# Token loads amid the first modulation tiles, column sums with stationary weights, condition rows spread on chip

**Profiler page.** How to read it: one execution, slowest core, us unless ns; L and a number is a source line. 1 busy time by engine, 2 the same in 40 slices (tenths; PEclk the granted TensorE clock), 3 DMA queues, 4 the chain that set the end, 5 groups by cost and what they waited for, 6 DMA issues and landing times.

```text
span 2611.8 us, 40256 instructions
## 1 busy us (share of the span) xinstructions
PE 2523.0 (97%) x14986; PEld 2317.2 (89%) x14986; DVE 1945.8 (75%) x3234; ACT 1146.7 (44%) x2124; POOL 784.1 (30%) x614
## 2 busy tenths in 40 slices
PE   7999999999988999999999999999999899999998
PEld 4999999988877899999999899999987787899997
DVE  5888788766488488888756888887567596877776
ACT  4533433443476362433344634333444474544443
POOL 1222121224177231222132312221223285333332
PEclk8999999999999999999999999999999999999999
DMA  6344445214430124444312244443123331133332
GB/s 242 101 146 140 131 129 158 73 60 149 106 90 1 57 85 134 130 138 145 113 61 72 83 141 130 129 146 113 61 65 134 98 78 42 60 102 98 101 104 83
DMA packets 132002, 276.17 MB, mean 106 GB/s; under 512 B 15584, under 2 KB 35296, under 8 KB 130528
## 3 DMA queue, kind: packets, MB, share of 16 engines
q1 hardware_dynamic: 131808, 273.60, 33.8%
HBM read 260.43 MB, written 13.11 MB: 105 GB/s over the span
## 4 chain that ended last, share of the span: by engine, by line
PE 81%; DVE 10%; issue 3%; ACT 3%; DMA 2%; SPq 1%; POOL 0%; ACTq 0%; DVEq 0%; POOLq 0%
PE ring L1831 39%; PE ring L1935 21%; PE ring L1946 15%; DVE wlo L1426 2%; DVE ptl L1251 1%; DVE neg_max L1228 1%; PE row L1767 1%; ACT pth L1090 1%; PE row L1752 1%; PE ring L1787 1%; DMA q<-qk_parts 1%; DVE xl L1538 1%; DVE rstd L1261 1%; DVE prob L1241 1%; DMA ada_early<-w_turned 1%
## 5 line engine op out<-in xcount | busy, mean ns | idle before, releaser
L1426 DVE TENSOR_TENSOR wlo<-raw,whi 128x512 fp32r<-128x512 f32 (+2 forms) x672 | 505.2, 762 | 280.7 <-ACT whi L948 280.1
L948 ACT ACTIVATE whi<-raw 128x512 fp32r<-128x512 f32 (+2 forms) x672 | 399.6, 606 | 374.2 <-PE ring L1935 229.6
L1831 PE MATMUL ring<-xh,whi 128*128 128x384 f32 (+1 forms) x1280 | 412.2, 322 | 1.8 <-DVE rstd L1405 1.5
L1831 PE MATMUL ring<-xl,whi 128*128 128x384 f32 (+1 forms) x1280 | 411.7, 322 | 0.0
L1831 PE MATMUL ring<-xh,wlo 128*128 128x384 f32 (+1 forms) x1280 | 411.5, 322 | 0.0
L1831 PE MATMUL ring<-th,whi 128*128 128x384 f32 (+1 forms) x960 | 313.7, 327 | 13.6 <-issue 6.2
L1831 PE MATMUL ring<-th,wlo 128*128 128x384 f32 (+1 forms) x960 | 312.4, 325 | 0.0
L1831 PE MATMUL ring<-tl,whi 128*128 128x384 f32 (+1 forms) x960 | 312.1, 325 | 0.0
L635 POOL TENSOR_TENSOR raw<-raw,s_two 128x512 f32<-128x512 f32 x80 | 116.8, 1460 | 622.5 <-DVE wlo L1426 579.4
L1433 DVE SCALAR_TENSOR_TENSOR ada_junk<-ada_tile,row 128x1024 bf16<-128x1024 f32 x256 | 301.3, 1214 | 0.0
L621 POOL TENSOR_TENSOR s_one<-raw 128x512 f32<-128x512 f32 x80 | 106.6, 1333 | 555.9 <-DMA raw<-w_gu 447.1
(11 more groups left out here) (221 smaller groups left out, 5492.4 us busy)
## 6 DMA issues: line engine op xcount, KB each, us to landing
raw<-w_gu SPq DMA_DIRECT2D x352, 256.0 KB, 3.0
ada_tile<-w_turned SPq DMA_DIRECT2D x130, 512.0 KB, 3.7
raw<-w_down SPq DMA_DIRECT2D x96, 256.0 KB, 3.5
raw<-w_down SPq DMA_DIRECT2D x64, 192.0 KB, 2.6
raw<-w_in SPq DMA_DIRECT2D x48, 256.0 KB, 3.4
raw<-w_down SPq DMA_DIRECT2D x64, 128.0 KB, 2.1
raw<-w_out SPq DMA_DIRECT2D x32, 256.0 KB, 8.4
ada_first<-w_first SPq DMA_DIRECT2D x4, 1536.0 KB, 13.3
```

Source lines behind the costliest of these rows:

```text
L948: act.activation(weights(q, 0, cols)[0], src[:, 0:cols], ACT.Copy).then_inc(whi_ready, 1)
L1426: dve.tensor_tensor(w_l, src[:, 0:cols], w_h.bitcast(F32), ALU.subtract).then_inc(wlo_ready, 1)
L1831: last = pe.matmul(out, w, x, start=(start and k == 0 and m == 0), stop=(k == HALF - 1 and m == 2), skip_group_check=not start)
```

**Old kernel.**

| what | value |
|---|---|
| time, median of 2 runs | 2611.11 us (2610.24 to 2611.99) |
| the profiled execution's own time | 2613.57 us |
| its span | 2611.8 us, 40256 instructions |
| PE busy | 2523.0 us (97%) |
| DVE busy | 1945.8 us (75%) |
| ACT busy | 1146.7 us (44%) |
| POOL busy | 784.1 us (30%) |
| HBM read | 260.43 MB |
| mean granted TensorE clock | 0.991 of full speed |

**Reference program.**

```python
def rms_norm(x, g):
    return x * lax.rsqrt(jnp.mean(x * x, axis=-1, keepdims=True) + NORM_EPS) * g

def modulate(x, shift, scale):
    return x * (1 + scale) + shift

def trunk_layer(h, hc, c, c_ctx, p, ...):
    mod = (silu(c) @ p['w_ada'] + p['b_ada'])[:, None, :]
    mod_c = silu(c_ctx) @ p['w_ada'] + p['b_ada']
    s1, sc1, g1, s2, sc2, g2, s3, sc3, g3 = jnp.split(mod, N_MOD, axis=-1)
    h = h + 0.5 * g1 * swiglu(modulate(rms_norm(h, p['g_ffn1']), s1, sc1), ...)
    hc = hc + 0.5 * g1c * swiglu(modulate(rms_norm(hc, p['g_ffn1']), s1c, sc1c), ...)
    ...
```

**Modification.** TensorE now makes ten tiles, in five units of two, with 128x128 weight blocks stationary and the two condition columns moving, so that the sums come out as columns; the rows, ScalarE's copies of them and the turns are gone. VectorE makes six tiles instead of four. The condition row is loaded once, on one partition (8 KB in place of 1 MB), TensorE spreads it over the partitions with a product with ones, and ScalarE applies silu from PSUM. The latent tokens are loaded after three units and two of VectorE's tiles. Their squares, sum and inverse root come before the last modulation tiles. ScalarE's squares of the context tokens move from ahead of the first `xh` to between `xh` 1 to 4.

```diff
-ADA_COLS = 384
-FIRST_UNITS = 4
-UC = ADA_COLS // P
+FIRST_UNITS = 5
+UC = 2
 FIRST_TILES = FIRST_UNITS * UC
+UNIT_ORDER = (4, 0, 1, 2, 3)
 EARLY = 2 * KD - FIRST_TILES
...
@@ loads
+            sp.dma_start(c_row[:], c_rows[0:1]).then_inc(c_row_loaded, 16)
...
-            load_first(0)
-            sp.dma_start(cond_row[:], c_rows).then_inc(rows_loaded, 16)
+            load_first(UNIT_ORDER[0])
             load_ada(FIRST_TILES)
-            load_first(1)
+            load_first(UNIT_ORDER[1])
+            load_first(UNIT_ORDER[2])
             load_ada(FIRST_TILES + 1)
+            for i in range(HALF):
+                load_x(i)
+            sp.dma_start(bias_ada[:], b_ada).then_inc(bias_loaded, 16)
+            load_early(FIRST_TILES + 2)
+            load_first(UNIT_ORDER[3])
+            load_early(FIRST_TILES + 3)
             for dst, src in ((gain, gains), (gain_final, g_final), (qkg, qk_gain), (sinks, sink), (chan, dft_chan)):
                 sp.dma_start(dst[:], src).then_inc(more_loaded, 16)
-            load_first(2)
-            load_early(FIRST_TILES + 2)
-            load_first(3)
-            load_early(FIRST_TILES + 3)
-            for i in range(HALF):
-                sp.dma_start(h[:, 2 * i:2 * i + 2, 0:SEQ], x_t[:, 2 * i:2 * i + 2]).then_inc(x_loaded[i], 16)
+            load_early(FIRST_TILES + 4)
+            load_first(UNIT_ORDER[4])
+            load_early(FIRST_TILES + 5)
             load_w(0, 2)
             sp.dma_start(h[:, :, SEQ:TOK], ctx_t).then_inc(ctx_loaded, 16)
...
@@ ScalarE, the norm
                 std(n, width, 0)
                 if n == 0:
-                    act.wait_ge(ctx_loaded, 16)
-                    for d in range(KD):
-                        square_ctx(d)
+                    split_hi(0, 2)
...
                         act.activation(xh[:, d, a:b], t1, ACT.Identity, bias=modv[:, c, col:col + 1]).then_inc(mod_done, 1)
+                        if n == 0 and p == 0 and 1 <= d <= HALF:
+                            if d == 1:
+                                act.wait_ge(ctx_loaded, 16)
+                            square_ctx(2 * d - 2)
+                            square_ctx(2 * d - 1)
...
@@ VectorE, the start
             for i in range(FIRST_TILES, FIRST_TILES + 2):
                 dve.wait_ge(ada_loaded[i % 2], 16)
                 ada_columns(i, ada_tile[:, i % 2], cond_row, ada_junk_first)
-            for i in range(FIRST_TILES + 2, FIRST_TILES + EARLY):
-                dve.wait_ge(early_loaded[i % 2], 16)
-                ada_columns(i, ada_early[:, i % 2], cond_row, ada_junk_first)
-            ada_bias(FIRST_TILES, FIRST_TILES + EARLY)
             for d in range(KD - 1):
                 sum_first(d)
+            early_columns(FIRST_TILES + 2)
+            dve.wait_ge(consts_ready, CONSTS)
+            widen_first(0, TOK)
+            for i in range(FIRST_TILES + 3, FIRST_TILES + EARLY):
+                early_columns(i)
+            dve.wait_ge(bias_loaded, 16)
+            ada_bias(FIRST_TILES, FIRST_TILES + EARLY)
...
-            split_lo(0, 2)
             norm(0, TOK, 0, 0)
...
@@ TensorE, the start
+            def first_unit(u):
+
+                pe.wait_ge(ada_first_loaded[u], 16)
                 for m in range(UC):
                     o = 2 * (UC * u + m)
-                    last = pe.transpose(ring[1][:, o:o + 2], ada_rows[:, u % 2, m * P:(m + 1) * P], ident[0:2, 0:2])
-                last.then_inc(first_turned, 1)
...
+                    for k in range(KD):
+                        last = pe.matmul(ring[1][:, o:o + 2], ada_first[u][:, m, k], scond[:, :, k], start=(k == 0), stop=(k == KD - 1))
+                last.then_inc(first_summed, 1)
+
+            pe.wait_ge(consts_ready, CONSTS)
+            pe.wait_ge(c_row_loaded, 16)
+            for c in range(2):
+                for a in range(0, D_MODEL, SEQ):
+                    last = pe.matmul(cond_wide[:, c, a:a + SEQ], ones[0:1, :], c_row[:, c, a:a + SEQ], start=True, stop=True)
+            last.then_inc(c_spread, 1)
+            pe.wait_ge(cond_ready, 1)
+            for u in UNIT_ORDER[0:3]:
+                first_unit(u)
             sum_chunks(0, TOK, 0)
+            first_unit(UNIT_ORDER[3])
             spread_rstd(0, TOK, 0)
+            first_unit(UNIT_ORDER[4])
```

More of the change, by code:

```diff
@@ L230, in build @@
         h = sb("h", [P, KD, TOK])
+        xh_at = at[0]
         xh = sb("xh", [P, KD, TOK], F32R)
@@ L278, in build @@
         cond_row = sb("cond_row", [P, 2, D_MODEL], F32, work + 75776)
+        c_row = sb("c_row", [1, 2, D_MODEL], F32, xh_at)
         m1 = sb("m1", [P, half], F32, work + 83968)
@@ L285, in build @@
         assert room >= 92160, room
-        ada_first = [sb(f"ada_first{i}", [P, KD, ADA_COLS], F32, work + 12288 * i) for i in range(4)]
-        ada_early = sb("ada_early", [P, 2, D_MODEL], F32, work + 49152)
+        ada_first = [sb(f"ada_first{i}", [P, UC, KD, P], F32, work + 8192 * i) for i in range(FIRST_UNITS)]
+        ada_early = sb("ada_early", [P, 4, D_MODEL], F32, work + 40960)
         sq_lat = sb("sq_lat", [P, 2, SEQ], F32, work + 57344)
@@ L291, in build @@
         ada_junk = sb("ada_junk", [P, 2, D_MODEL], BF16, work + 75776)
-        ada_rows = sb("ada_rows", [2, 2, ADA_COLS], F32, work + 83968)
         sq_ctx = sb("sq_ctx", [P, KD, CTX], F32, work)
@@ L340, in build @@
         cond_ready, qkg_ready = sem("cond_ready"), sem("qkg_ready")
-        ada_first_loaded = [sem(f"ada_first_loaded{i}") for i in range(4)]
+        ada_first_loaded = [sem(f"ada_first_loaded{i}") for i in range(FIRST_UNITS)]
         ada_loaded = [sem("ada_loaded_even"), sem("ada_loaded_odd")]
-        early_loaded = [sem("early_loaded_even"), sem("early_loaded_odd")]
+        early_loaded = [sem(f"early_loaded{i}") for i in range(4)]
+        c_row_loaded, c_spread, bias_loaded = sem("c_row_loaded"), sem("c_spread"), sem("bias_loaded")
         rows_loaded, rows_ready = sem("rows_loaded"), sem("rows_ready")
@@ L346, in build @@
         ada_biased, first_ready = sem("ada_biased"), sem("first_ready")
-        ada_row_mm, ada_row_read, first_turned = sem("ada_row_mm"), sem("ada_row_read"), sem("first_turned")
+        first_summed = sem("first_summed")
         gate_ready = sem("gate_ready")
@@ L478, in _ @@
             sp.dma_start(cond[:], c_cols).then_inc(const_loaded, 16)
-            sp.dma_start(bias_ada[:], b_ada).then_inc(const_loaded, 16)
+            sp.dma_start(c_row[:], c_rows[0:1]).then_inc(c_row_loaded, 16)
             def source(kind, *at):
@@ L507, in load_early, with load_x @@
             def load_early(i):
-                sp.dma_start(ada_early[:, i % 2], w_turned[i - FIRST_TILES]).then_inc(early_loaded[i % 2], 16)
+                e = i - FIRST_TILES - 2
+                sp.dma_start(ada_early[:, e], w_turned[i - FIRST_TILES]).then_inc(early_loaded[e], 16)
             def load_first(u):
                 sp.dma_start(ada_first[u][:], w_first[u]).then_inc(ada_first_loaded[u], 16)
-            load_first(0)
-            sp.dma_start(cond_row[:], c_rows).then_inc(rows_loaded, 16)
+            def load_x(i):
+                sp.dma_start(h[:, 2 * i:2 * i + 2, 0:SEQ], x_t[:, 2 * i:2 * i + 2]).then_inc(x_loaded[i], 16)
+            load_first(UNIT_ORDER[0])
             load_ada(FIRST_TILES)
-            load_first(1)
+            load_first(UNIT_ORDER[1])
+            load_first(UNIT_ORDER[2])
             load_ada(FIRST_TILES + 1)
+            for i in range(HALF):
[4 more added lines that the diff above has]
+            load_early(FIRST_TILES + 3)
             for dst, src in ((gain, gains), (gain_final, g_final), (qkg, qk_gain), (sinks, sink), (chan, dft_chan)):
                 sp.dma_start(dst[:], src).then_inc(more_loaded, 16)
-            load_first(2)
-            load_early(FIRST_TILES + 2)
-            load_first(3)
-            load_early(FIRST_TILES + 3)
-            for i in range(HALF):
-                sp.dma_start(h[:, 2 * i:2 * i + 2, 0:SEQ], x_t[:, 2 * i:2 * i + 2]).then_inc(x_loaded[i], 16)
+            load_early(FIRST_TILES + 4)
+            load_first(UNIT_ORDER[4])
+            load_early(FIRST_TILES + 5)
             load_w(0, 2)
@@ L926, in act_ffn @@
                 if i == PLAIN and n in plan.first_ada:
-                    widen_rows((0, 2, 3).index(n) + 2)
+                    widen_rows((0, 2, 3).index(n) + 1)
         @block.scalar
@@ L1028, in _ @@
             act.preload_act_table(ACT.Silu)
-            act.wait_ge(const_loaded, 16 * 2)
+            act.wait_ge(const_loaded, 16)
             act.activation(scond[:], cond[:], ACT.Silu).then_inc(cond_ready, 1)
-            act.wait_ge(rows_loaded, 16)
-            act.activation(cond_row[:], cond_row[:], ACT.Silu).then_inc(rows_ready, 1)
+            act.wait_ge(c_spread, 1)
+            for c in range(2):
+                last = act.activation(cond_row[:, c], cond_wide[:, c], ACT.Silu)
+            last.then_inc(rows_ready, 1)
             act.preload_act_table(ACT.Sqrt)
```

(36 more changed lines are left out.)

**After the run.** The edit cost 0.6% of the run time.

The kernel after takes 2626.26 us (median of 9 runs, 2621.49 to 2630.72) against 2610.4 us (median of 8) for the kernel before on the same chip: ratio 1.006, interval 1.005 to 1.0071. It is 16 us slower, within 2% and outside my range. The profiled execution has a span of 2627.2 us against 2611.8.

What follows compares the result with a forecast made beforehand. Loading was taken to bound the start: 6.4 us gained at the first modulated tile, some given back through the context squares' 2.55 us and the context root some 2.2 us late, net about 4.2 us: 2607 us, range 2602 to 2611.

Steps and rivals of the forecast that it cites:

- the last turned tile: At the start, all that is left behind the loads: landing at 29.5 to 30 us, after about 10.3 MB.
- The start: First 65 us: token sum, root and spread hide under loading; first modulated tile near 34.4 instead of 40.79, 6.4 us gained.
- The price of the moved context squares: In the first products: TensorE waits for their sum before the fourth k tile; context root some 2.2 us late.
- The spread on chip: In the start's loading: counted only as 1 MB of condition rows less ahead of the last turned tile.
- The rival I named: First products: narrow products idle TensorE, half clock costs 5 us more; 2612 with late context root; over 2% slower given 0.005.

**Why the prediction was wrong.**

**The main cause: TensorE's ten modulation tiles ran at 1.2 GHz and became the chain.** The kernel after took 2626.26 us against 2610.4. I had written that behind the loads only the last turned tile is left, and had put no price on TensorE's new products. They are 160 matmul records, each behind a 128x128 float32 weight load, at 0.214 us each: 34 us, on top of 7.19 us for the spread of the condition rows, 3.4 us for the token sums and 1.0 us for the spread of the root, without a gap from 3.16 to 48.7 us, while the loads, which the prediction thought binding, no longer stood in the chain of work that ended last. With the same weight loads and 96 columns streamed instead of 2, the records fell to about 0.11 us from about 15 us on and the kernel took 2612.48 us (ratio to before 1.0004, 0.9995 to 1.0014); with the condition stationary and the weights streamed it took 2612.99 us. Either edit brings back some 13 to 14 of the 16 us. That is the failed step: the sum took the last load and VectorE's work behind it as all that is left, put TensorE's products at nothing, and the size of the term left out hung on the clock.

**How the profile tells it.** The granted clock is printed as 1.00 for the whole stretch, and TensorE as busy in all of every window from 10 to 48 us. The level must be read from the spacing of equal records: in the kernel before, a record with the same load took 0.11 us while TensorE was at 2.4 GHz (two records in 0.22 us, at 35.5 us) and 0.22 after it fell to 1.2 GHz (0.44, at 37.2 us, where the granted clock is printed as 0.50). In the kernel before TensorE streamed 384 columns a record from 8.1 us on, and the records went from 0.64 to 0.32 us apart at about 12 us; in the kernel after it streamed 2 columns a record from 10.35 on and the records never came closer. The first products after it were at 1.2 GHz as well, up to 67.7 us; the kernel before had left that level at 53.0, its first products having started 9.5 us earlier.

The Trainium skill, page "TensorE: Matmul & The Clock Gate", section "Part 1: The HAM clock gate (the "warmup" mystery)", says that the gate follows how busy TensorE has been recently. By that rule alone, with TensorE busy all the time, the tiles would have run at the upper level for most of their time, some 17 us instead of 34 (an estimate: 160 records at 0.107 us). The trace does not agree, since with a busy share of 1.00 from 10 to 48 us the records stayed at 0.214 us. The measurement decides: here the profile's busy share did not tell the level. The same page of the Trainium skill, section "LDWEIGHTS (loading the stationary operand)", has a load take its columns divided by 1.2, in ns, which for 128 is an estimate of 107 ns; the float32 records agree with it at the upper level (0.107 to 0.11 us) and take twice that at the lower one.

**The start was oversold even with the clock back.** I had the first modulated tile near 34.4 us. In the kernel with 96 columns it was begun at 38.17. Two things were off. I had the last turned tile land at 29.5 to 30 us; it landed at 32.1 (issued at 19.36 in the kernel after, 12.7 us to landing; the same 32.1 with 96 columns). And I missed a wait: ScalarE scales the query gains, for which it waits for five constants, before it takes the root of the tokens. With 96 columns the last of them landed at 27.4 us, 2.3 us after TensorE had the sums; VectorE stood still for 3.6 us and had three of its six tiles (6.9 us) still to do after it. I had counted one tile behind the loads. VectorE began its last tile at 33.64, 1.5 us after it had landed. So 2.1 us of the miss are the later landing and 1.5 the wait. The lead of the first product was 2.8 us, not 6.4.

**The price of the moved context squares was right in kind and too small.** I said that TensorE would wait for their sum before the fourth k tile and that the context root would come 2.2 us late against the shifted work. TensorE waited 3.2 us in the kernel after, the root came 3.4 us late by that measure (63.07 against 50.10, with the first product at 53.03 against 43.48), and with the squares back ahead of the first tiles the context stage began 5.0 us sooner in the trace (63.9 instead of 68.9 us). The squares come two at a time behind the tiles, and GpSimd adds them at 0.7 us and more each, so the sum is ready only after the last pair, at 60.8 us. The wait also goes with a longer stay at the lower level: 14.7 us from the first product on, against 9.5 in the kernel before and 8.5 with the squares put back. In the times that edit alone gave 2623.8 us, against 2626.26, with overlapping intervals.

**The spread on chip.** I named it only as bytes saved. It holds TensorE for 7.19 us, and with the rows loaded instead TensorE began its tiles at 6.69 us and not at 10.35; that kernel took 2618.92 us, 7 less than with the spread. With TensorE and not the loads binding the start, the 1 MB saved bought nothing. In the kernel with 96 columns the rows were not tried loaded.

**The rival I named had the right engine and a wrong place.** I had the narrow products leave TensorE idler, with its clock back later, at a cost of 5 us in the first products behind. The engine was not idle in them at all, and the low level cost most inside the narrow products: 34 us against 17 at the upper level. The clock did come back later behind the first product too (14.7 us after it, against 9.5), as the rival has it, but there TensorE had stood idle for other reasons: 4.3 us for the first tile and 3.2 us for the context sum. That its figure, 2612 us, is what the change gives once its tiles run at the upper level is luck: it was summed from other terms.

**What stays open.** With 96 columns streamed and the context squares back ahead of the first tiles, the context stage began 3.6 us ahead of the kernel before, yet it took 2611.12 us against 2610.18. The last stage took 364.5 us against 355.9 in one profile each, of which some 5 us go with more time at the lower level (6.8 us lost against 1.7). Loading the condition rows saved 7 us in the times and 3.6 at the first product.

Such stretches come back all along every trace, a different number of them in each. From 100 us to the last root they add up, as (1 - granted clock) x time, to an estimated 12.0 us in the kernel before, 11.9 in the kernel after, 8.5 with 96 columns, 11.9 with the orientation undone, 5.1 with the context squares put back, 6.8 with the condition rows loaded and 11.9 with 96 columns and the squares together. Against the kernel after, the profile with the rows loaded took 6.6 us less from its first context tile to its last root, and 5.1 of that goes with this difference. Whether the edits cause it or it is chance, one profile each does not show. The spread of runs of these kernels, up to 9 us, is as large as these remainders.

**What to carry to other kernels.**

Price every matmul that a change adds, at both levels of the clock, from records of the same shape; here a product of few columns behind a 128-column float32 load cost two records, each 0.11 us at 2.4 GHz and 0.21 at 1.2. Do not take the level at the start of a kernel from the granted clock or from the busy share: read it from how far apart equal records are. When work is moved out of the shadow of the loads, follow each engine's queue in order, as ScalarE's wait for an unrelated constant held up the root in the kernel with 96 columns.

**What the runs showed of the hardware that was not expected.**

- TensorE was busy without a gap from 10 to 48.7 us and stayed at 1.2 GHz with 2 columns streamed a load; with 96 columns it went to 2.4 GHz at about 15 us.
- Before those tiles TensorE had streamed 512 columns a record for 7.19 us, from a single partition (the spread of the condition rows, 0.90 us a record), in the kernel after as in the one with 96 columns, and the record spacing behind it was that of 1.2 GHz in both. In the kernel before it streamed 384 columns a record from 128 partitions and the spacing halved at about 12 us. Which of the differences counts was not tried.
- Streaming 96 columns instead of 2 cost nothing that the windows show: before the level rose, 11 records fit in 2 us in both kernels.
- In the kernel with 96 columns the level fell again around 25 us, right after the 1.9 us of token sums with one column a load, though records of 96 columns followed at once: the windows show 0.82, then 0.50 until 32 us. In the kernel that also had the context squares back the same token sums stood at 23.0 to 24.9 us, and the granted clock stayed at 1.00 until 38 us. With one profile each, what made the difference is not shown.

The windows of the kernel with 96 columns, 24 to 34 us:

```profile
24.00:26.00 2.00, 1.95 (x15) 1.87 (x14) 0.43 (x2) 0.00 (x0) 0.00 (x0) 0.82 1.10 382
26.00:28.00 2.00, 2.00 (x11) 2.00 (x11) 0.00 (x0) 0.45 (x3) 0.00 (x0) 0.50 1.03 429
...
32.00:34.00 2.00, 2.00 (x19) 2.00 (x19) 2.00 (x5) 1.21 (x2) 0.00 (x0) 0.97 1.10 354
```

Here the granted clock does show the fall, and the records a window drop to 11 with it.
